# Squares of a half norm added across its four pairs before the sum over the partitions

### What does this kernel compute?

```python
def rms_norm(x, gain):
    xf = x.astype(jnp.float32)
    y = xf * lax.rsqrt(jnp.mean(xf * xf, axis=-1, keepdims=True) + RMS_EPS)
    return (y * gain.astype(jnp.float32)).astype(x.dtype)

h = x                                   # 4 x 8192 tokens, 1024 features
h = h + 0.5 * swiglu(rms_norm(h, g_ffn1), w_ffn1_in, w_ffn1_out)      # 2816 wide
u = rms_norm(h, g_mix)                  # attention over a window of 128, and a gated convolution
h = h + mixed @ w_mix_out
h = h + memory_cross_attention(rms_norm(h, g_xattn), rms_norm(mem, g_mem), w_xq, w_xkv, w_xo)
h = h + 0.5 * swiglu(rms_norm(h, g_ffn2), w_ffn2_in, w_ffn2_out)
return rms_norm(h, g_final)
```

### What was edited?

For the 36 paired norms, VectorE adds all four parts into one bf16 accumulator of 128x512, and TensorE sums that once: part 0 is added from its two chunks straight into the accumulator, each later part is first added within `sqn` and then to the accumulator. One slot two or more after the last square takes TensorE's four matmuls and VectorE's single copy to `sm`, and the root follows in the same slot. There is an accumulator for each half of a tile in the FFN norms, and one for the mixer's (`N2`, `H2`), which lies where `qr` lies and so waits for the end of the attention scores; the rotated q in turn waits for the accumulator to be read. `sqn` is freed by VectorE rather than by TensorE.

```diff
--- before.py
+++ after.py
@@ -220,12 +220,12 @@
 
     def sums(nk, sq, ss, root):
         for q in range(parts(nk)):
-            late = 1 if nk[0] in ("X", "H1") and paired(nk) else 0
             put(sq[q], "sq", nk, q)
-            if paired(nk):
-                put(sq[q] + 1, "pre", nk, q)
-            put(ss[q] + late, "ss", nk, q)
-        put(root + late, "root", nk)
+            put(sq[q] + 1 if paired(nk) else ss[q], "pre" if paired(nk) else "ss", nk, q)
+        if paired(nk):
+            root = max(root, sq[-1] + 2)
+            put(root, "ss", nk, 3)
+        put(root, "root", nk)
 
     def scaled(ck, slots):
         for q, k in enumerate(slots):
@@ -496,6 +496,8 @@
     gcol = sb("gcol", [128, GCOLS], F32)
     cbf = sb("cbf", [128, 3, 128], BF16)
     ones = sb("ones", [128, 1], BF16)
+    accs = [sb(f"acc{i}", [128, 512], BF16) for i in range(2)]
+    accm = at("accm", [128, 512], BF16, qr_addr)
     maskb = sb("maskb", [128, 4, 128], BF16)
     sinks = sb("sinks", [128, 2, 8], F32)
     mhalf = sb("mhalf", [128, 4], F32)
@@ -597,6 +599,9 @@
         for kind, *a in kinds:
             if kind == "bc" and not direct(a[0]):
                 r_rs.take(a[0])
+
+    def acc_of(nk):
+        return accm if nk[0] in ("N2", "H2") else accs[nk[2]]
 
     def root_row(ck):
         return ps[:, B.of(("bc", ck)), 0:128 * blocks(ck)] if direct(ck) else rs[r_rs.of(ck)][:, :]
@@ -744,9 +749,17 @@
             key = ("ss", nk, q)
             b = open_bank(key, "x")
             t = sq_dst(nk, q)
-            for s in seen.need(("pre", nk, q) if paired(nk) else ("sq", nk, q), ("ones",)):
-                e.wait_ge(*s)
-            n = 1 if paired(nk) else t.shape[1]
+            if paired(nk):
+                t = acc_of(nk)
+                for s in seen.need(("acc", nk), ("ones",)):
+                    e.wait_ge(*s)
+                for blk in range(4):
+                    m = e.matmul(ps[:, b, blk:blk + 1], lhsT=t[:, blk * 128:(blk + 1) * 128], rhs=ones[:, 0:1], start=True, stop=True)
+                m.then_inc(*pe_full.tick(("bank", key), ("accread", nk)))
+                return
+            for s in seen.need(("sq", nk, q), ("ones",)):
+                e.wait_ge(*s)
+            n = t.shape[1]
             for blk in range(blocks(nk)):
                 for i in range(n):
                     m = e.matmul(ps[:, b, blk:blk + 1], lhsT=t[:, i, blk * 128:(blk + 1) * 128], rhs=ones[:, 0:1],
@@ -1279,20 +1292,33 @@
             key = ("ss", nk, q)
             t, n = sm[r_sm.take(nk)], blocks(nk)
             prev = r_sm.prev(nk)
-            for s in seen.need(("bank", key), ("ssum", nk, q - 1) if q else ("smfree", prev) if prev is not None else None):
+            first = paired(nk) or q == 0
+            for s in seen.need(("bank", key), ("ssum", nk, q - 1) if not first else ("smfree", prev) if prev is not None else None):
                 e.wait_ge(*s)
             src = ps[:, B.of(key), 0:n]
-            if q == 0:
+            if first:
                 m = e.tensor_copy(out=t[:, 0, 0:n], in_=src)
             else:
                 m = e.tensor_tensor(out=t[:, 0, 0:n], in0=t[:, 0, 0:n], in1=src, op=ALU.add)
             m.then_inc(*dve_norm.tick(("free", key), ("ssum", nk, q)))
 
         def presum(nk, q):
-            t = sq_dst(nk, q)
-            for s in seen.need(("sq", nk, q)):
-                e.wait_ge(*s)
-            e.tensor_tensor(out=t[:, 0, :], in0=t[:, 0, :], in1=t[:, 1, :], op=ALU.add).then_inc(*dve_norm.tick(("pre", nk, q)))
+
+            t, acc = sq_dst(nk, q), acc_of(nk)
+            where = "m" if nk[0] in ("N2", "H2") else nk[2]
+            for s in seen.need(("sq", nk, q), *([("accread", in_acc[where]) if in_acc[where] is not None else None,
+                                                 ("Sdone", nk[1]) if where == "m" else None] if q == 0 else [])):
+                e.wait_ge(*s)
+            if q == 0:
+                e.tensor_tensor(out=acc[:, :], in0=t[:, 0, :], in1=t[:, 1, :], op=ALU.add).then_inc(
+                    *dve_norm.tick(("part", nk, q), ("sqread", nk, q)))
+                in_acc[where] = nk
+                return
+            e.tensor_tensor(out=t[:, 0, :], in0=t[:, 0, :], in1=t[:, 1, :], op=ALU.add).then_inc(*dve_norm.tick(("pair", nk, q)))
+            for s in seen.need(("pair", nk, q), ("part", nk, q - 1)):
+                e.wait_ge(*s)
+            e.tensor_tensor(out=acc[:, :], in0=acc[:, :], in1=t[:, 0, :], op=ALU.add).then_inc(
+                *dve_norm.tick(("part", nk, q), ("sqread", nk, q), *([("acc", nk)] if q == 3 else [])))
 
         def scale(ck, q):
 
@@ -1514,6 +1540,7 @@
             e.tensor_tensor(out=hM[:, d, :], in0=ps[:, B.of(key), :], in1=hM[:, d, :], op=ALU.add).then_inc(
                 *dve_out.tick(("free", key), ("hMw", H, d)))
 
+        in_acc = {0: None, 1: None, "m": None}
         e.memset(ones[:, :], 1.0).then_inc(*dve_const.tick(("ones",)))
         e.memset(mhalf[:, :], -0.5).then_inc(*dve_const.tick(("mhalf",)))
         e.memset(zprev[:, :, :], 0.0).then_inc(*dve_const.tick(("zprev0",)))
@@ -1559,7 +1586,7 @@
                 elif kind == "qP":
                     H, c = a
                     rope(("q", H, c), ("qP", H, c), 512, 128, qr[:, c, :], 0.125,
-                         [("kxfree",), ("added", ("q", H, c - 1) if c else ("k", H))], ("qr", H, c))
+                         [("kxfree",), ("accread", ("H2", H - 1)), ("added", ("q", H, c - 1) if c else ("k", H))], ("qr", H, c))
                 elif kind == "v":
                     H, = a
                     for s in seen.need(("bank", ("v", H)), ("Vdone", H - 1), ("vtok", H, -1)):
```

### Where does the old version spend its time?

The page is one execution under the profiler, slowest core; times in us unless marked ns, Lnnn a source line. Parts: engine busy times, 40 slices in busy tenths (PEclk is TensorE's granted clock), DMA queues, the critical chain, the costliest instruction groups (busy, mean ns, idle before and its releaser), DMA issues.

```text
span 2675.1 us, 45494 instructions; the slowest of 8 cores (2669.3 to 2675.1 us)
## 1 busy us (share of the span) xinstructions
PE 2616.6 (98%) x15018; PEld 1293.8 (48%) x15018; DVE 1590.5 (59%) x3394; ACT 799.4 (30%) x1782; POOL 354.1 (13%) x699
## 2 busy tenths in 40 slices
PE   6999999999999999999999999999999999999997
PEld 3555544454455445444544455445444544454443
DVE  3643667457745775566567645864577656556334
ACT  2223234233332333233423233323243423332011
POOL 2111111110211111101111111111101110101000
PEclk9999999999999999999999999999999999999999
DMA  8888896667876768887499567885866896446652
GB/s 174 134 154 164 196 221 119 139 134 167 173 193 143 141 130 190 173 190 130 115 195 215 93 140 153 166 180 149 161 127 120 227 196 122 85 107 147 127 85 85
DMA packets 159475, 405.17 MB, mean 151 GB/s; under 512 B 13840, under 2 KB 19600, under 8 KB 159248
## 3 DMA queue, kind: packets, MB, share of 16 engines
q0 software_dynamic: 68288, 235.14, 50.9%
q1 hardware_dynamic: 90960, 167.11, 21.0%
HBM read 548.05 MB, written 55.71 MB: 226 GB/s over the span
## 4 chain that ended last, share of the span: by engine, by line
PE 94%; DVE 3%; DMA 1%; issue 1%; POOL 0%; ACT 0%; DVEq 0%; SPq 0%; POOLq 0%; ACTq 0%
PE ps L697 44%; PE ps L689 42%; PE ps L955 4%; PE ps L893 1%; DVE uF L1306 1%; DMA xst<-h 1%; PE ps L930 1%; PE ps L919 1%; PE ps L765 1%; PE ps L752 1%; PE ps L907 1%; DMA hF<-x 0%; DVE uM L1306 0%; DVE hF L1318 0%; PE ps L823 0%
## 5 line engine op out<-in xcount | busy, mean ns | idle before, releaser
L697 PE MATMUL ps<-uF,wt 128*128 128x512 bf16 x5632 | 1287.2, 380 | 8.8 <-DVE uF L1306 5.9
L697 PEld LDWEIGHTS ps<-uF,wt 128*128 128x128 bf16 x5632 | 539.8, 98 | 637.5 <-issue 27.1
L689 PE MATMUL ps<-act,wt 128*128 128x512 bf16 x2816 | 631.9, 379 | 0.1
L1054 ACT ACTIVATE sg<-ps 128x512 f32<-128x512 f32 (+1 forms) x374 | 216.2, 578 | 953.0 <-PE ps L697 806.9
L689 PEld LDWEIGHTS ps<-act,wt 128*128 128x128 bf16 x2816 | 269.8, 98 | 310.4 <-issue 2.7
L1246 DVE SCALAR_TENSOR_TENSOR sg<-sg,ps 128x512 f32<-128x512 f32 (+1 forms) x374 | 247.2, 661 | 221.2 <-ACT sg L1054 219.8
L1272 DVE SCALAR_TENSOR_TENSOR hF<-ps,hF 128x512 f32<-128x512 f32 x256 | 176.6, 690 | 257.2 <-PE ps L689 196.2
L1256 DVE TENSOR_TENSOR act<-sg,ps 128x512 bf16<-128x512 f32 x352 | 242.1, 688 | 121.9 <-PE ps L697 94.9
L689 PE MATMUL ps<-uM,wt 128*128 128x512 bf16 x1024 | 242.4, 379 | 4.3 <-ACT pT L1141 1.9
L1673 POOL DMA_DIRECT2D wt<-w_ffn_in x176 | 96.3, 552 | 681.6 <-PE ps L697 248.8
L689 PEld LDWEIGHTS ps<-uM,wt 128*128 128x128 bf16 x1024 | 94.5, 98 | 121.9 <-issue 17.1
(11 more groups left out here) (180 smaller groups left out, 2166.4 us busy)
## 6 DMA issues: line engine op xcount, KB each, us to landing
wt<-w_ffn_in POOLq DMA_DIRECT2D x176, 512.0 KB, 10.2
wt<-w_ffn_out POOLq DMA_DIRECT2D x64, 512.0 KB, 7.3
xst<-h SPq DMA_DIRECT2D x56, 512.0 KB, 18.4
xst<-x SPq DMA_DIRECT2D x48, 512.0 KB, 10.2
hF<-x SPq DMA_DIRECT2D x32, 512.0 KB, 16.2
wt<-w_cx POOLq DMA_DIRECT2D x32, 512.0 KB, 11.7
h<-hF SPq DMA_DIRECT2D x16, 1024.0 KB, 15.1
wt<-w_mo POOLq DMA_DIRECT2D x32, 512.0 KB, 9.3
```

The lines of the kernel that those rows point to most:

```text
L689: m = e.matmul(out, lhsT=a, rhs=b, start=i == 0, stop=i == len(pairs) - 1)
L697: m = e.matmul(out, lhsT=a, rhs=b, start=i == 0, stop=i == len(pairs) - 1)
L1054: e.activation(out=t[:, 0:n], in_=ps[:, B.of(unit), 0:n], func=AF.Tanh, scale=0.5).then_inc(*act_gate.tick(("sg", unit)))
```

### What were the times without the change?

| | |
|---|---|
| median of 3 runs | 2676.06 us (2675.04 to 2957.62) |
| the profiled execution: its time, and the span of its slowest core | 2676.68 us, 2675.1 us |
| spans of the 8 cores | 2669.3 to 2675.1 us |
| mean granted TensorE clock | 0.997 to 0.998 |
| busy: TensorE matmul / VectorE / ScalarE / GpSimd | 2616.6 / 1590.5 / 799.4 / 354.1 us |
| mean DMA rate | 151 GB/s |

### What was predicted before the run?

TensorE was taken to bound the kernel, busy 2616.6 of 2675.1 us. 2676.1 - 10.8 for dropped matmul groups + 1 for stalls gave about 2666 us, range 2659 to 2674, with VectorE's added work mostly in slack.

### Did it help?

New time over old: 1.0113, so slower.

The changed kernel takes 2706.3 us (median of 6), against 2675.6 us before in the same sessions: ratio 1.0113, 95% interval 1.0101 to 1.0126, so 30.8 us or 1.1% slower. Forecast were 2666 us and a range to 2674.

The account below looks back on a forecast made before the run.

Parts of the forecast that it names:

- the root comes no later in slots for the mixer's norms: Mixer's norms: the root keeps its slot or comes earlier, and its users stand several slots on; no size given.
- 1 us for stalls: TensorE's stream: new waits that VectorE's added work puts into it, allowed at 1 us.
- 257.2 us before the residual updates: VectorE: residual updates idle 257.2 us in total, so two adds back to back (0.83 us) mostly fall in slack.
- The matmuls dropped, 10.8 us for 108 groups: TensorE, 36 paired norms: three of four groups of one-column matmuls go, 108 at 0.10 us, saving 10.8 us.
- VectorE's added work, 28.6 us net: VectorE, paired norms: 45.0 us of added adds less 16.4 us of dropped PSUM adds, to about 1619 us busy.
- The way to the other side: Mixer's slots: VectorE's net 28.6 us holds PSUM banks and TensorE waits for all of it; 2694 us, 0.7% slower.

### Why was the prediction wrong?

**The main cause, which the prediction had no term for: on-chip memory.** The prediction priced the accumulators in matmuls and adds and took their 2048 bytes a partition as free. They came out of the ring of buffers that holds the mixer's weight tiles, which fell from 19040 to 16992 bytes; three tiles of the mixer's output weights (`w_mo`) could then be loaded only one slot ahead of their use, where it had been 24, and TensorE waited 22.2 us for them. Leaving 2048 bytes unused in the kernel before, with nothing else changed, cost 22.5 us by itself; giving the ring its bytes back in the changed kernel (the rows of roots in bf16, which changes nothing that can be told by itself: 2674.8 us) took it from 2706.3 to 2680.1 us, 26.2 us of the 30.8 that are to be explained.

**The slot of the sum.** The prediction said that the root comes no later in slots for the mixer's norms, and that is so; what it did not see is that for seven of the eight norms behind the first FFN (`H1`) the last sum comes one slot earlier than before. The prediction allowed 1 us for stalls because VectorE has idle time in total, 257.2 us before the residual updates. But an engine that takes its work in order has slack only where its queue is short, and just there it stood behind 4.9 us of scaling: TensorE waited 10.3 us for the FFN norms' accumulators, 9.7 of them at these seven sums. Putting the sum back one slot later took the kernel with the restored ring from 2680.1 to 2668.9 us, 11.2 us, with VectorE's adds as they were. The early slot is not the whole cause of the waits: in the kernel before, without accumulators, the same seven sums put one slot earlier waited 5.3 us, and with the accumulator's adds in VectorE's queue 9.7 us.

**The matmuls dropped, 10.8 us for 108 groups.** The sign was right and the size somewhat high. With the ring's bytes and the slot given back, the changed kernel takes 2668.9 us against 2675.6: 6.7 us gained, after 2.8 us of waits for the mixer's accumulator and what else VectorE's work costs. Tripling the groups in the kernel before put them at 8.7 us for 108 (6.3 to 10.3 by the interval); in the timeline a group takes 0.10 us, as predicted. The term to read off is 8.7, and the rest is within what those runs can tell.

**VectorE's added work, 28.6 us net.** By line, after the change (count, busy us, mean ns, idle before):

```profile
L1317 DVE TENSOR_TENSOR sqn<-sqn 128x512 bf16<-128x512 bf16 x108 | 44.9, 416 | 0.0
...
L1320 DVE TENSOR_TENSOR acc<-acc,sqn 128x512 bf16<-128x512 bf16 x60 | 25.5, 425 | 6.2
L1320 DVE TENSOR_TENSOR accm<-accm,sqn 128x512 bf16<-128x512 bf16 x48 | 20.4, 425 | 5.0
...
L1313 DVE TENSOR_TENSOR acc<-sqn 128x512 bf16<-128x512 bf16 x20 | 8.3, 415 | 0.0
L1313 DVE TENSOR_TENSOR accm<-sqn 128x512 bf16<-128x512 bf16 x16 | 6.6, 415 | 0.0
...
L1302 DVE TENSOR_TENSOR sm<-sm,ps 128x4 f32<-128x4 f32 (+1 forms) x13 | 2.0, 153 | 11.5 <-PE ps L765 11.4
```

The adds come to 105.7 us where there were 60.1, and the small ones fall from 18.1 to 2.0: 29.5 us net, well forecast. By itself it cost little: with the slot and the ring's bytes given back the kernel is 6.7 us faster than before while VectorE does all of this. The 1 us allowed for stalls was still too small, as the mixer's accumulator alone makes TensorE wait 2.8 us.

**The way to the other side** was looked for in VectorE holding PSUM banks (2694 us). The kernel ended beyond it, at 2706.3 us, by the two mechanisms above and not by that one, since with both put right and all of VectorE's work in place it is faster than before. How the parts measured on their own add up: 22.5 us for the lost bytes in the kernel before, 11.2 us for the slot and -8.7 us for the groups make 25.0 us of the 30.8. Of the rest, 2.6 us may be the longer waits for `w_mo` in the changed kernel and 2.8 us the waits for the mixer's accumulator. The differences are good to about 3 to 6 us each, so the agreement is no closer than that.

**What stays open:** why TensorE waits longer for the `w_mo` tiles in the changed kernel (20.4 us on average over the cores) than in the kernel before with the same bytes for the ring (17.8), and why tripled groups add 0.081 us each to the whole and 0.10 us in the timeline. What VectorE's added work costs at the early slot, apart from the slot, has no run of its own: the waits of 9.7 and 5.3 us are all there is.

### What carries over to other kernels?

A new buffer is never free in a kernel whose last allocation is "whatever is left": work out what it takes that from, and in whole tiles, since here 2048 bytes decided whether three tiles were loaded 24 slots ahead or one. When a producer's last step and its consumer's are counted in slots, compare both places before and after; idle time summed over a kernel says nothing of the queue at one point. A bubble that repeats on a saturated engine and names a transfer nobody changed points at memory: the Trainium skill, "Perfetto Trace Analysis", section "Optimization Strategy", says that consistent bubbles can mean there is not enough SBUF or PSUM for the next tile, and the three waits for `w_mo` here, 22.2 us in all, fit that.

### What was not expected of the hardware?

A wait of a few microseconds may or may not cost more behind it. Between 1380 and 1440 us, by windows, core 0 and core 6 in one execution of the kernel before:

```profile
1380.00:1440.00 60.00, 55.09 (x282) 25.86 (x281) 44.16 (x75) 13.33 (x29) 8.48 (x16) 0.94 0.97 211
```

```profile
1380.00:1440.00 60.00, 55.93 (x304) 26.40 (x303) 47.32 (x85) 14.48 (x31) 8.56 (x16) 1.00 1.02 214
```

and core 0 in the kernel before with bf16 rows of roots:

```profile
1380.00:1440.00 60.00, 58.53 (x318) 27.68 (x316) 49.23 (x89) 16.12 (x37) 9.43 (x17) 1.00 1.03 220
```

In the first, TensorE waited 3.0 us for one step of VectorE's scaling (`uM`) and the clock fell behind it. In the second it waited 1.9 us for the same step and the granted clock stayed at 1.00. In the third that wait is missing, and so is the loss of clock: in this stretch the first loses 7.0 us against it. Differences of a few microseconds between two such kernels can hang on it, one more reason to take the last digits of the sums above lightly.

The weight loads of 128 columns with a one-column matmul behind each cost 0.10 us for four in the timeline, 25 ns a pair, though the profile of the kernel with the groups tripled gives 163 ns for such a matmul and 96 ns for such a load: only distances between starts tell what they take.
